# The last two expert tiles dealt to tokens by 0/1 products, and the second tile placed by products

## What was changed

The second tile's rows are placed by a second 0/1 product (`C1`, built on VectorE by `vector_second`), and the gather of tile 1 is dropped. The list's read-back is issued between the gate and the up load of the second tile instead of ahead of both. The scatters of the last two tiles are dropped: `yrows` is zeroed in HBM during the first attention, read back into `sum` once the third-last tile's scatter has landed, added, turned and folded into `h` ahead of the last tile's down product; the outputs of the last two tiles are split into high and low on chip and dealt to tokens by products with 0/1 matrices (`hot0`, `hot1`). The second block's first norm and its first projection move into the first stage, ahead of the barrier; the 4-column projection (`tensor_weigh`) stays behind it.

```diff
+    def vector_second(self, dve):
+        C, dst = buf["C1"], buf["dst"]
+        nc.vector.tensor_scalar(dst[:, :], dst[:, :], float(P), None, ALU.subtract).then_inc(self.found2, 1)
+        dve.wait_ge(self.found2, 1)
+        for tt in range(TT):
+            nc.vector.tensor_scalar(C[:, tt, :], c.k("iota"), dst[:, tt:tt + 1], None, ALU.is_equal)\
+                .then_inc(self.found2, 1)
+        for tt in range(TT):
+            dve.wait_ge(self.found2, tt + 2)
+            nc.vector.scalar_tensor_tensor(out=C[:, tt, :], in0=c.k("iota"), scalar=dst[:, TT + tt:TT + tt + 1],
+                                           in1=C[:, tt, :], op0=ALU.is_equal, op1=ALU.add).then_inc(self.found2, 1)
...
             self.load(sp, i, 0, i - 1)
+            if not self.later(i, 2):
+                self.route.read(sp)
             self.load(sp, i, 4, i - 1)
...
+        for j in (3, 7):
+            wait_apart(sp, *self.parted(l, j), self.passed_sp)
+        wait_apart(sp, self.scattered, 16 * l + 16, self.passed_sp)
+        rows = self.c.a["yrows"].rearrange("(k t p) d -> t p k d", k=2, p=P)
+        for tt in range(TT):
+            for k in range(2):
+                sp.dma_start(self.buf["sum"][k][:, tt, :], rows[tt, :, k, :]).then_inc(self.sum_in[tt], 16)
+
+    def zero(self, sp):
+        sp.wait_ge(self.blank, 1)
+        for i in range(PAIRS // P):
+            sp.dma_start(self.c.a["yrows"][i * P:(i + 1) * P, :], self.buf["zeros"][:, :]).then_inc(self.zeroing, 16)
...
-        gather(1)
+        gather(2)
         self.ring.rest(pool, self.ring_job)
-        gather(2)
         repeat(pool, self.count(pool), body, peel=2)
         l = self.last(pool)
-        free_y(l - 1)
-        scatter(l - 1)
-        free_y(l)
-        scatter(l)
...
         def turn_x(i):
-            pe.wait_ge(self.gathered, 16 * i)
+            if not self.later(i, 2):
+                return place_x(i)
+            pe.wait_ge(self.gathered, 16 * i - 16)
...
+        for m in range(DC):
+            if m >= len(free):
+                pe.wait_ge(self.folded, m - len(free) + 1)
+            for tt in range(TT):
+                pe.wait_ge(self.summed, tt + 1)
+                mm = nc.tensor.transpose(c.ps[:, free[m % 5], P * tt:P * tt + P],
+                                         buf["sum"][0][:, tt, P * m:P * m + P], c.k("ident"))
+            mm.then_inc(self.flipped, 1)
         down(n, n, end=True)
+        pe.wait_ge(self.folded, DC)
+        pe.wait_ge(self.hot, 2 * TT)
+        for some in (range(5), range(5, DC)):
+            for tile in range(2):
+                ...
+                for m in some:
+                    ...
+                    for part in range(2):
+                        mm = nc.tensor.matmul(c.bank(DEALT[m]), y[part][:, P * m:P * m + P], hot,
+                                              start=(tile == 0 and part == 0), stop=(tile == 1 and part == 1))
...
@@ first_half
                 experts.tensor(pe)
+                select.tensor_project(pe)
...
                 experts.scalar(act)
+                select.scalar_weights(act)
+                for m in range(DC):
+                    after.high(act, 0, m, c.p("g_mix2", 0, DC))
+                    after.square(act, 0, m, buf["after_sq"])
+                after.invert(act, 0)
...
                 experts.vector_first(dve)
+                route.vector_second(dve)
                 experts.vector(dve)
+                for m in range(DC):
+                    dve.wait_ge(experts.dealt, m + 1)
+                    after.add(0, m, c.bank(DEALT[m]))
+                    if m:
+                        after.low(dve, 0, m - 1, c.p("g_mix2", 0, DC))
+                        after.accumulate(dve, 0, m - 1, buf["after_sq"])
...
@@ second_half
-                for i in range(DC):
-                    if i >= 5:
-                        pe.wait_ge(norms.added, i - 4)
-                    for tt in range(TT):
-                        pe.wait_ge(ysum, tt + 1)
-                        mm = nc.tensor.transpose(c.ps[:, 3 + i % 5, P * tt:P * tt + P], y[:, 0, tt, P * i:P * i + P],
-                                                 c.k("ident"))
-                    mm.then_inc(turned, 1)
-                select.tensor_project(pe)
+                select.tensor_weigh(pe)
+                pe.wait_ge(c.cleared, 1)
```

More of the change, by code:

```diff
@@ L964, in __init__, with begin @@
         self.c, self.ring, self.j0, self.norms, self.buf = c, ring, j0, norms, buf
-        (self.w_in, self.w_high, self.w_ok, self.weighed, self.evac, self.meaned, self.step, self.sq, self.varred,
-         self.rooted, self.rotated, self.ready, self.scored, self.reluded, self.accd, self.kready, self.logged,
-         self.turned, self.taken, self.centred, self.wi_ok, self.half, self.scaled, self.marked) = (
+        (self.w_in, self.w_high, self.w_ok, self.weighed) = (
+            st.sem(f"sel_{n}") for n in ("w_in", "w_high", "w_ok", "weighed"))
+    def begin(self, st, buf):
+        self.buf.update(buf)
+        (self.evac, self.meaned, self.step, self.sq, self.varred, self.rooted, self.rotated, self.ready, self.scored,
+         self.reluded, self.accd, self.kready, self.logged, self.turned, self.taken, self.centred, self.wi_ok,
+         self.half, self.scaled, self.marked) = (
              st.sem(f"sel_{n}") for n in (
-                 "w_in", "w_high", "w_ok", "weighed", "evac", "meaned", "step", "sq", "varred", "rooted", "rotated",
-                 "ready", "scored", "reluded", "accd", "kready", "logged", "turned", "taken", "centred", "wi_ok",
-                 "half", "scaled", "marked"))
+                 "evac", "meaned", "step", "sq", "varred", "rooted", "rotated", "ready", "scored", "reluded", "accd",
+                 "kready", "logged", "turned", "taken", "centred", "wi_ok", "half", "scaled", "marked"))
     def sync(self, sp):
@@ L981, in tensor_project @@
             for i in range(3):
+                if j == 0:
+                    pe.wait_ge(self.norms.added, i + 1)
                 mm = c.product(c.bank(i), (w[i][0][:, j, :], w[i][1][:, j, :]),
@@ L986, in tensor_project, with tensor_weigh @@
         self.norms.mean(pe, 0)
+    def tensor_weigh(self, pe):
+        c, x, buf = self.c, self.norms.x, self.buf
         pe.wait_ge(self.w_ok, 1)
@@ L1553, in low_o @@
             dve.wait_ge(self.o_high, n)
+            if n == 1:
+                dve.wait_ge(self.zeroing, 16 * PAIRS // P)
             nc.vector.tensor_tensor(buf["o_low"][:, n - 1, :], oraw[:, :], buf["o_high"][:, n - 1, :].bitcast(F32),
@@ L1710, in __init__ @@
         (self.rec_in, self.step, self.expd, self.exp_in, self.counted, self.prefixed, self.sorted, self.back,
-         self.found, self.listing, self.m_ok, self.ordered) = (st.sem(f"route_{n}") for n in (
+         self.found, self.listing, self.m_ok, self.ordered, self.found2) = (st.sem(f"route_{n}") for n in (
              "rec_in", "step", "expd", "exp_in", "counted", "prefixed", "sorted", "back", "found", "listing", "m_ok",
-             "ordered"))
+             "ordered", "found2"))
     def load(self, sp):
@@ L1841, in vector @@
         then(nc.vector.tensor_copy(dsti[:, :, :].rearrange("p k t -> p (k t)"), dst[:, :]))
-        dve.wait_ge(self.rec_in, 48)
+        dve.wait_ge(self.rec_in, 32)
         for k in range(2):
@@ L1846, in vector @@
         mm.then_inc(self.listing, 1)
+    def vector_second(self, dve):
+        c, nc, buf = self.c, self.c.nc, self.buf
+        C, dst = buf["C1"], buf["dst"]
[8 more added lines that the diff above has]
+                                           in1=C[:, tt, :], op0=ALU.is_equal, op1=ALU.add).then_inc(self.found2, 1)
     def vector_sort(self, dve):
@@ L1863, in vector_sort @@
         nc.vector.tensor_copy(c.tiles[:, :], tl[:, :]).then_inc(self.sorted, 1)
+DEALT = (0, 1, 2, 3, 7, 4, 5, 6)
 class Experts:
@@ L1874, in __init__ @@
         self.gathered, self.scattered = gathered, scattered
+        self.sum_in = [st.sem(f"moe_sum_in{t}") for t in range(TT)]
+        (self.blank, self.zeroing, self.summed, self.flipped, self.folded, self.yhigh, self.ylow, self.hot, self.tok,
+         self.dealt) = (st.sem(f"moe_{x}") for x in (
+             "blank", "zeroing", "summed", "flipped", "folded", "yhigh", "ylow", "hot", "tok", "dealt"))
         self.w_in = [st.sem(f"moe_w_in{half}") for half in range(6)]
@@ L1966, in gather @@
         def gather(i):
-            emit_wait(pool, self.turned, 2 * i)
-            emit_wait(pool, self.gathered, 16 * i - 16)
+            if self.later(i, 3):
+                pool.wait_ge(self.turned, 2 * i)
+            emit_wait(pool, self.gathered, 16 * i - 32)
             src = c.slots[:, bass.ds(i, 1), 0:2].rearrange("p a x -> p (a x)")
             nc.gpsimd.tensor_copy(gi[:, 0:2], src).then_inc(self.idx, 1)
-            wait_apart(pool, self.idx, i, self.passed_pool)
+            wait_apart(pool, self.idx, i - 1, self.passed_pool)
             nc.gpsimd.indirect_dma_start(
@@ L2007, in gpsimd @@
```

(138 more changed lines are left out.)

14 lines of the change are left out of this document (4 added, 10 removed).

## What the kernel has to compute

```python
def hier_moe(x, ...):            # 16 experts in 4 groups, 2 of a group per token
    xt = x.reshape(n_tok, D)
    ... # combine[token, group, expert]: two weights per token, the others 0
    for g in range(N_GROUPS):
        e = slice(g * EXPERTS_PER_GROUP, (g + 1) * EXPERTS_PER_GROUP)
        h = silu(einsum('nd,edf->nef', xt, w_gate[e])) * einsum('nd,edf->nef', xt, w_up[e])
        ...
x = x + hier_moe(rmsnorm(x, norm_ffn[i]), ...)
# second block
xn = rms_norm(h, norm_mix_g[layer])
qa, ka, va, qi, ki, wi, qb, kb, vb = _split(xn @ w_in, EVEN_SPLITS)
```

## The kernel as it stood

| | before |
|---|---|
| time, median of 3 runs | 1905.16 us |
| the profiled execution's own time | 1907.92 us |
| its span | 1906.0 us |
| TensorE busy | 1798.4 us, 94% |
| VectorE busy | 1034.1 us, 54% |
| ScalarE busy | 913.3 us, 48% |
| GpSimd busy | 647.7 us, 34% |
| moved by DMA | 252.71 MB |

### Profiler output for the unedited kernel

The page is one execution under the profiler, slowest core; times in us unless marked ns, Lnnn a source line. Parts: engine busy times, 40 slices in busy tenths (PEclk is TensorE's granted clock), DMA queues, the critical chain, the costliest instruction groups (busy, mean ns, idle before and its releaser), DMA issues.

```text
span 1906.0 us, 23618 instructions
## 1 busy us (share of the span) xinstructions
PE 1798.4 (94%) x8318; PEld 1423.2 (75%) x8318; DVE 1034.1 (54%) x1867; ACT 913.3 (48%) x1558; POOL 647.7 (34%) x365
## 2 busy tenths in 40 slices
PE   5999996899999599989999999999999999999997
PEld 4777765688887467767788888887776788888885
DVE  4455535899997468864555555223335555555212
ACT  4555543788886234444444444322446544444321
POOL 3222233111121033324344444443442344444442
PEclk9999998999999799999999999999999999999998
DMA  5332412899996222212222233333431223332332
GB/s 185 128 129 67 144 56 78 347 384 389 386 380 261 96 78 82 67 52 66 69 98 96 93 100 97 97 95 94 129 99 55 68 90 99 100 99 90 99 93 72
DMA packets 67127, 252.71 MB, mean 133 GB/s; under 512 B 12812, under 2 KB 16013, under 8 KB 54618
## 3 DMA queue, kind: packets, MB, share of 16 engines
q1 hardware_dynamic: 61962, 243.37, 37.5%
q0 software_dynamic: 5072, 8.11, 1.1%
HBM read 248.05 MB, written 15.29 MB: 138 GB/s over the span
## 4 chain that ended last, share of the span: by engine, by line
PE 54%; ACT 2%; DVE 1%; issue 0%; POOL 0%; DVEq 0%; ACTq 0%
PE ps L207 16%; PE ps L209 16%; PE ps L208 16%; PE ps L514 1%; PE ps L527 1%; PE ps L537 1%; ACT prob L647 1%; PE ps L565 1%; ACT probT L654 0%; PE ps L545 0%; DVE selb L1153 0%; DVE m L1152 0%; POOL ring_wl L274 0%; PE ps L560 0%; DVE fo L2538 0%
## 5 line engine op out<-in xcount | busy, mean ns | idle before, releaser
L274 POOL TENSOR_TENSOR ring_wl<-ring_w,ring_wh 128x1024 fp32r<-128x1024 f32 (+1 forms) x229 | 542.7, 2372 | 936.1 <-ACT ring_wh L266 936.0
L207 PE MATMUL ps<-two_x_high,ring_wh 128*128 128x512 f32 x1064 | 422.4, 397 | 0.0
L209 PE MATMUL ps<-two_x_high,ring_wl 128*128 128x512 f32 x1064 | 414.7, 390 | 0.0
L208 PE MATMUL ps<-two_x_low,ring_wh 128*128 128x512 f32 x1064 | 414.7, 390 | 0.0
L266 ACT CAST ring_wh<-ring_w 128x1024 fp32r<-128x1024 f32 (+1 forms) x229 | 235.1, 1029 | 207.2 <-PE ps L209 206.2
L207 PEld LDWEIGHTS ps<-two_x_high,ring_wh 128*128 128x128 f32 x1064 | 200.0, 188 | 50.1 <-issue 8.3
L208 PEld LDWEIGHTS ps<-two_x_low,ring_wh 128*128 128x128 f32 x1064 | 200.1, 188 | 42.9 <-issue 2.4
L209 PEld LDWEIGHTS ps<-two_x_high,ring_wl 128*128 128x128 f32 x1064 | 200.0, 188 | 42.2
L918 ACT ACTIVATE acc<-ps,param 128x512 f32<-128x512 f32 x88 | 68.6, 780 | 171.6 <-DVE ps L938 171.6
L207 PE MATMUL ps<-hid_high,ring_wh 128*128 128x512 f32 x352 | 136.9, 389 | 0.0
L208 PE MATMUL ps<-hid_low,ring_wh 128*128 128x512 f32 x352 | 136.9, 389 | 0.0
(11 more groups left out here) (309 smaller groups left out, 3185.0 us busy)
## 6 DMA issues: line engine op xcount, KB each, us to landing
ring_w<-in_w_ff_up SPq DMA_DIRECT2D x88, 512.0 KB, 3.6
one_wg<-in_w_gate SPq DMA_DIRECT2D x32, 1024.0 KB, 7.8
one_wu<-in_w_up SPq DMA_DIRECT2D x32, 1024.0 KB, 8.0
one_wd<-in_w_down SPq DMA_DIRECT2D x32, 1024.0 KB, 8.4
ring_w<-in_w_ff_down SPq DMA_DIRECT2D x32, 448.0 KB, 3.3
ring_w<-in_w_da SPq DMA_DIRECT2D x24, 512.0 KB, 3.6
ring_w<-in_w_ff_down SPq DMA_DIRECT2D x16, 512.0 KB, 3.5
ring_w<-in_w_rel SPq DMA_DIRECT2D x12, 512.0 KB, 3.9
```

The source lines that it names most:

```text
L207: mm(out, wh, xh, start=start, stop=False)
L208: mm(out, wh, xl, start=False, stop=False)
L209: return mm(out, wl, xh, start=False, stop=stop)
L274: self.c.nc.gpsimd.tensor_tensor(self.low[s][:, 0:k, :], self.slab[s][:, 0:k, :], self.high[s][:, 0:k, :].bitcast(F32), ALU.subtract).then ...
```

## A guess before measuring

TensorE is busy 94% of the span, so only its waits can be won: second tile 5 to 8 us, end 6 to 8, zeroing costing perhaps 1, about 13 us in sum, giving 1892 us, range 1882 to 1903.

## Measured

The edit saved 0.77% of the run time.

The kernel after takes 1890.24 us (median of 4 runs, 1889.86 to 1891.67), the kernel before 1904.72 us (4 runs, 1902.1 to 1908.8). The ratio is 0.9923, with a 95% interval of 0.9905 to 0.9942, so the change saves 14.5 us by the medians. The two profiled executions lie further apart: 1890.29 us with a span of 1888.4 us, against 1907.92 us and 1906.0 us, which is 17.6 us of span.

What follows compares the result with a forecast made beforehand.

Steps and rivals of the forecast that it cites:

- The second tile: At the second expert tile, placing replaces the gather; first product at about 339 instead of 344.49, gain 5 to 8 us.
- The nine new VectorE operations: Small operations needed for the second placing, ahead of the first expert tile; said to delay that tile by some 2.5 us.
- The placing was to keep the clock up: At the second tile, the placing runs beside the SiLU table load's wait for the list (until 329.30) and keeps the clock up.
- The end: Between last expert tile and second block: reload beside the last tile, dealing products about 7 us; net gain 6 to 8 us.
- The projection's start: After the last expert tile, the second block's projection can start near 641, some 13 us earlier.
- the price of the barrier behind the projection: Stage change now behind the projection: about 5 us of idle time for inversion and barrier, and a slower restart.
- Zeroing the row buffer: Early in the kernel, adds 4 MB of writes, costing perhaps 1 us.

## Afterwards

### Why the prediction was right, and which steps of it missed

The forecast was 1892 us, faster by about 13 us, with a range of 1882 to 1903 us; 1890.24 us were measured, 14.5 us faster. The main cause of the outcome is the end of the experts. Before, the last two tiles' outputs went out by scatters, the stage ended, and TensorE waited 17.32 us for the rows to come back ahead of the next norm. Now their outputs are dealt to the tokens by products on chip, the other rows are read back during the last tile, and the norm's projection runs ahead of the stage's barrier. The stretch from the turn after the last tile (the transposes behind that tile's gate and up products) to the second block's first query tile shrank from 78.48 to 68.03 us, 10.45 us. Some 1.3 us of this can be the clock's, as the same old ending took 77.17 us in the kernel with only the second tile changed. With the new ending alone the kernel took 1897.82 us beside 1907.19 us for the one before, 9.4 us less. Part of the forecast's closeness is luck: the end gave more than its 6 to 8 us, and between the two profiles the second tile kept 5.0 us, the least of its 5 to 8.

- **The second tile: 5 to 8 us were forecast, 6.16 us measured** from the first placing to its first weight product, of which 5.0 us are left at the end of the loop. With this part alone the kernel took 1900.58 us, 6.6 us under the one before. The mechanism held: the 13.37 us wait for the gathered rows is gone, a placing of 7.30 us stands in its place, and the tile list's arrival from HBM does not hold it up, as the table load that waits for the list starts at 325.50 us, at the placing's beginning.
- **The nine new VectorE operations were to delay the first tile by some 2.5 us.** This held nearly in size: they occupy VectorE for 2.03 us (311.27 to 313.30) right ahead of the low halves that the first product needs, and that product comes 11.56 us after the first placing's start instead of 9.50, 2.06 us later. TensorE's wait for the low halves grew only from 0.56 to 1.20 us, because the first placing itself took 10.35 us instead of 8.95, with a granted clock of 0.70 instead of 0.82. That is not the operations' doing: with the second tile gathered again, and so without them, it took 10.34 us.
- **The placing was to keep the clock up.** This step failed. The placing itself ran at full clock (granted 1.00 from 320 to 330 us), but behind it TensorE waits 2.53 us for weights, and from 335.35 to 339.76 us the granted clock was 0.61: products at the second tile's start take 0.63 us each, until the row at 339.76 us has 0.40. Before, those products ran at 0.40 from 345.26 us on. The loop behind takes 1.12 us longer in the full change, and 260.17 us against 259.01 with the second tile's part alone. With only the gather put back, the second tile's first products were slow too (0.50 granted from 342.29 to 347.55 us) and the loop took 261.18 us, so the loss is not the placing's own; set against that kernel, the way from the first placing to the turn after the last tile is 6.24 us shorter (299.24 to 293.00).
- **The end: 6 to 8 us were forecast, 10.45 us measured.** The projection's start, said to come some 13 us earlier, came 12.19 us earlier when both are counted from the turn after the last tile. The step that failed is the price of the barrier behind the projection, put at about 5 us of idle time and a slower restart, a figure that no row of the kernel before carried: TensorE waited 1.69 us, of which ScalarE's inversion is most (650.67 to 652.02 us), the products behind it ran at a granted clock of 1.00, and the way from the projection to the first query tile grew by 1.74 us. The old barrier is no measure for the new one. There ScalarE came to the next stage 9.55 us after the beginning of its last copy (622.53 to 632.08 us). In this time the copy (1.07 us) was followed by the last scatter, issued at 624.85 us and landed 3.2 us later, and behind its landing by GpSimd's drain, the instruction with which GpSimd ends the stage and which the timeline leaves out: the trace has it from 628.25 to 631.83 us, 3.58 us. After the change the drain is as long, but runs from 627.57 to 631.22 us beside the dealing products, and no scatter is open. The Trainium skill, DMA: Bandwidth & Descriptors, section Anatomy of one DMA, says that a transfer's semaphore fires only when its last byte is confirmed in the target memory, and that HBM is the heaviest target. The trace agrees as far as it shows the 3.2 us from the issue of this scatter into HBM to its landing.
- **The order around the barrier is not the main gain.** With the norm and the projection put back behind it and all else kept, the kernel took 1893.33 us and the stretch 70.96 us: 2.93 us of the 10.45.
- **Zeroing the row buffer was to cost perhaps 1 us.** It cost nothing that shows: the writes are issued from 24.24 to 32.83 us, the next weight load follows at 32.95 us instead of 32.87, and TensorE reaches the first turn at 42.80 us instead of 42.76.
- **Not foreseen: 2.98 us ahead of the first placing**, in the profiled executions, where the change adds no product. They are the clock's, as the last section shows. By the medians the change saves 14.5 us rather than the 17.6 of the two profiles, so this share is not to be counted on as the change's own.

### What to carry to other kernels

Ahead of a stage's end, ask which transfer the next stage reads back and whether its last part can stay on chip: here 7.25 us of extra products took the last scatters, the old barrier and the reload out of TensorE's path, and its longest wait there fell from 17.32 to 9.76 us. Price a barrier by what each engine still has to do when it comes, not by what the old one cost at another place: the old one stood behind a scatter's landing (3.2 us) and GpSimd's drain (3.58 us), the new one only behind ScalarE's inversion (1.35 us), with 1.69 us of wait. An early win in a loop that is full on TensorE was kept to the end but for about 1 us; check that with the length of the loop, as the same rows give it before and after.

### What the runs showed of the hardware

The granted clock differed in stretches that do the same work after the same wait. In both kernels TensorE waits 2.29 us for a turn near 42.8 us; the same four transposes then take 1.12 us before and 0.66 us after:

```profile
42.76 1.12 PE L1347 MATMUL ps<-const,one_vT 128*128 128x128 f32 x4 [2.29 <-ACT one_vT L1468]
```

```profile
42.80 0.66 PE L1356 MATMUL ps<-const,one_vT 128*128 128x128 f32 x4 [2.29 <-ACT one_vT L1477]
```

The windows of before and of after (window, length, busy of each engine with its instructions, granted clock, DMA share, GB/s) show two places where the 2.98 us went:

```profile
44.00:48.00 4.00, 4.00 (x14) 2.18 (x15) 2.58 (x8) 1.24 (x3) 2.07 (x1) 0.76 0.24 40
...
252.00:256.00 4.00, 3.28 (x11) 2.62 (x12) 2.41 (x2) 2.50 (x4) 4.00 (x3) 0.76 0.48 132
```

```profile
44.00:48.00 4.00, 4.00 (x21) 2.75 (x18) 2.45 (x9) 2.61 (x8) 2.15 (x1) 1.00 0.22 47
...
252.00:256.00 4.00, 4.00 (x20) 3.29 (x19) 2.51 (x2) 2.36 (x4) 4.00 (x2) 1.00 0.74 197
```

Between 44 and 48 us and between 252 and 256 us the kernel before spends time at the lower level, 1.2 GHz, and the one after does not, with waits of 2.29 and 2.33 us ahead of the two stretches in both kernels. In the kernel with only the second tile changed, whose program is that of before up to the routing, the window at 252 us was granted 1.00 and the one at 44 us 0.66. In the kernel with only the end changed, whose program up to the routing is that of after, zeroing included, they were 1.00 and 0.57:

```profile
44.00:48.00 4.00, 4.00 (x14) 1.72 (x10) 2.52 (x9) 1.60 (x5) 2.13 (x1) 0.66 0.17 50
...
252.00:256.00 4.00, 3.10 (x14) 2.61 (x15) 2.23 (x2) 2.67 (x4) 4.00 (x3) 1.00 0.37 131
```

```profile
44.00:48.00 4.00, 4.00 (x13) 2.14 (x10) 2.60 (x9) 2.09 (x7) 2.27 (x1) 0.57 0.15 40
...
252.00:256.00 4.00, 2.88 (x13) 2.42 (x14) 2.02 (x2) 2.90 (x4) 4.00 (x3) 1.00 0.36 131
```

So neither the change's zeroing nor any other of its parts decides it, and the first placing starts between 302.34 and 305.46 us in the profiles of the five kernels. The Trainium skill, TensorE: Matmul & The Clock Gate, Part 1, says that the number of slow products at a start differs from run to run of one kernel. Taken over to the waits inside a kernel, the same stretches would cost anything from nothing to the 2.98 us seen here, whatever the kernel; the spread of 3.12 us between the five profiles agrees. The repeated times bear it out only in part: the eleven of the kernel before lie within 6.39 us, the four of the kernel after within 1.81 us. What sets the level in one execution stays open: there is one profile of each kernel.

GpSimd's drain at the end of the first stage took from 3.50 to 3.72 us in all five profiles, whether a scatter had landed just before it (3.58 us before, 628.25 to 631.83) or long before (3.65 us after, 627.57 to 631.22). Where it was the last to come to the barrier it stood on the path, where it ran beside products it cost nothing.
